# Reordering the tile-preparation steps of ScalarE and VectorE in the expert stages of a two-layer decoder trunk

## The chip, the cores and the metric

The kernel is one program on one core of a Trainium2 chip. The metric is the device time of one execution in microseconds (us). Besides it, one execution was recorded by the hardware profiler. In what follows PE is TensorE (the matmul engine; PEld are its weight loads), DVE is VectorE, ACT is ScalarE, POOL is GpSimd and SP is the engine that issues most DMAs (SPq is its queue in the trace). L1012 is line 1012 of the kernel's file.

## The reference

Two layers (`DEPTH = 2`) over 512 tokens of width 1024. Each has a mixer (sliding-window attention beside a convolution module) and then an expert retrieval, which is where the change lies:

```
def peer(h, w_query, sub_keys, u_tab, v_tab):
    q = (xt @ w_query).reshape(T, N_RET_HEADS, 2, HALF_KEY)
    s = jnp.einsum('thpd,hpnd->thpn', q, sub_keys)
    s_half, i_half = lax.top_k(s, TOPK_HALF)
    ...
    top_s, pos = lax.top_k(cand_s, TOPK)
    ids = jnp.take_along_axis(cand_i, pos, axis=-1)
    gates = jax.nn.softmax(top_s, axis=-1)
    ...
        a = jax.nn.gelu(jnp.einsum('chkd,cd->chk', u_tab[idc], xc).astype(jnp.float32), approximate=False)
        coef = (gc * a).astype(xc.dtype)
        return jnp.einsum('chk,chkd->cd', coef, v_tab[idc])
```

The two `top_k` steps pick 16 of 128 keys twice, and then 16 of the 16 x 16 pairs. `u_tab` and `v_tab` have 16384 rows of 1024 for each layer; a token uses 128 of them (8 heads, 16 each).

## The kernel before

For 384 of the 512 tokens the expert part is done densely. `peer_u` and `peer_v` are each read whole, as 128 tiles of 128 x 1024 f32 (512 KB), out of `stream`. The **U stage** multiplies all tiles of `peer_u` with the tokens and writes gelu of the result to a scratch in HBM. While it runs, DVE first finds the top 16 (the routing part, 28 tiles), and then builds one-hot matrices for groups of 8 tokens, from which PE makes the matrix of gates: 48 groups, spread over tiles 33 to 116 (`group_tile(g) = 33 + g*85//48`). The **W stage** multiplies gates and gelus into coefficients (`coef`) and accumulates, over the 128 tiles of `peer_v`, the coefficients times the tile in PSUM. The other 128 tokens are done sparsely: POOL gathers rows (`gbuf`, four slots), DVE forms dot products in the U stage (`dot`, L1741) and adds weighted rows in the W stage (`weigh`, L1914).

Each f32 tile is multiplied in three passes: a rounded high part times a high part (8 matmuls), and then two f16 cross terms (16 matmuls). So every tile has to be prepared in three steps after its load into one of four slots:

- **high**: ACT rounds `raw` to `w_hi` (`high_at`, L1000, and `high_in`, L1007). It waits for the load.
- **low**: DVE computes `w16[:, s, 0]`, the remainder (`u_low`, L1716, in the U stage; `weight_low`, L1935, in the W stage). It waits for high of the same tile. POOL does it for four tiles of the U stage (L559, L562).
- **half word**: ACT scales `w_hi` to f16, `w16[:, s, 1]` (`half_word`, L1012). It waits for low of the same tile, since `w16` lies over `raw`.

PE's first pass over a tile (L667 in the U stage, L924 in the W stage) needs high; its second (L670 and L671, L927 and L928) needs the half word. PE's `tile_done` frees the slot, and SP then issues the load of the tile four later (L458). SP's queue also holds the reads of gelus and gates (`load_cg`, L505 and L507).

In the W stage the coefficients of a tile are prepared in the same manner: `mix(k)` on DVE (L1922 and L1923) forms `coef`, `coef_high(k)` on ACT (L1264 and L1265) makes `cf16[1]` and `cf_hi`, and `mixed_low(k)` on DVE (L1929) makes `cf16[0]` and waits for `coef_high(k)`. PE's first pass over tile k waits for `mixed_low(k)`.

The order of work on each engine is written out by hand, and every engine works its list strictly in order. In the loop of the W stage, ACT's list for a step k is coef_high(k+1), high(k+2), half word(k+1); DVE's (`w_step`) is weight_low(k+1), mixed_low(k+1), mix(k+2), weigh(k). After every eighth step DVE also reduces one row block for the next layer (`w_row`, L1355). In the U stage, `u_tile(u)` on ACT is high(u+2), half word(u+1), and then gelu of tile u (L1256), which waits for PE's tile u, with the DMA that stores it. Behind it come two copies of a group's result (`stage`, L1288), where tile u has a group. DVE's list in this stage is: all lows up to one tile beyond the group's tile, then the group's four one-hot operations (L1895 to L1900), then two or three `dot`s. Of the 47 steps from one group to the next, 36 are two tiles wide, so that two lows stand back to back ahead of the group, and 11 are one tile wide.

Of the kernel before, what the change touches and what calls it, by code (L numbers as in the profile page):

```python
# [79 lines left out]
I_U = 84  # L80
I_W = I_U + NKEYS
NT = I_W + NKEYS
# [89 lines left out]
def build_trunk(nc, stream, u_rows, ada, params_d, keys_d, con_d, x_d, c_d, pos_d, c_scr, g_scr, out_d):  # L172
    with ExitStack() as ctx:
# [792 lines left out]
        def _(act):  # L966
# [25 lines left out]
            with act.Fori(0, DEPTH) as l:  # L992
                def read_no(i):

                    return l * (NE // 2) + i // 2 + 2

                def high_at(i):
                    act.wait_ge(loaded[i % 4], (l * (NT // 4) + i // 4 + 1) * 16)
                    if I_QRY <= i < NT:
                        nc.scalar.mul(w_hi[:, i % 4], raw[:, i % 4], W_UP).then_inc(hi_done, 1)  # L1000
                    else:
                        nc.scalar.copy(w_hi[:, i % 4], raw[:, i % 4]).then_inc(hi_done, 1)

                def high_in(s, i0, r):

                    act.wait_ge(loaded[s], (l * (NT // 4) + r + i0 // 4 + 1) * 16)
                    nc.scalar.mul(w_hi[:, s], raw[:, s], W_UP).then_inc(hi_done, 1)  # L1007

                def half_word(s, g):

                    act.wait_ge(lo_done, g + 5)
                    nc.scalar.mul(w16[:, s, 1], w_hi[:, s].bitcast(F32), X_DOWN).then_inc(w16_done, 1)  # L1012

                def half_word_at(i):

                    half_word(i % 4, l * NT + i)
# [66 lines left out]
                for i in range(I_Q + C):  # L1083
# [10 lines left out]
                    else:  # L1094
                        k = i - I_K if i < I_V else i - I_Q + 2
# [152 lines left out]

                def u_tile(u):

                    high_at(I_U + u + 2)
                    half_word_at(I_U + u + 1)
                    b = u % 2
                    act.wait_ge(g_st[b], (l * (NKEYS // 2) + u // 2) * 16 + 16)
                    act.wait_ge(tile_done, l * NT + I_U + u + 5)
                    nc.scalar.activation(g_out[:, b], ps[:, b, 0:ND], ACT.Gelu).then_inc(bank_read[b], 1)  # L1256
                    act.wait_ge(bank_read[b], read_no(I_U + u))
                    act.dma_start(g_scr[u], g_out[:, b]).then_inc(g_st[b], 16)

                def coef_high(s, r):  # L1260

                    act.wait_ge(tile_done, l * NT + I_W + 4 * r + s + 1)
                    act.wait_ge(cg_free, l * (NKEYS + 4) + 4 * r + s + 5)
                    nc.scalar.mul(cf16[s][:, 1], coef[:, s % 2], X_DOWN)  # L1264
                    nc.scalar.mul(cf_hi[s][:], coef[:, s % 2], X_DOWN).then_inc(cf_hid, 1)  # L1265

                u = 0
                while u < EXP_TILE:
                    u_tile(u)
                    u += 1  # L1270
                act.wait_ge(g_exp, 2 * l + 1)
                nc.scalar.activation(t16[:], t16[:], ACT.Exp).then_inc(g_exp, 1)
                while u < U_ROUTE:
                    u_tile(u)
                    u += 1
                g = 0
                while u < NKEYS:
                    if u == NKEYS - 1:
                        coef_high(0, 0)
                    u_tile(u)  # L1280
                    while g < GROUPS and group_tile(g) == u:
                        hb = g // HALF_GROUPS
                        if g % HALF_GROUPS == 0:
                            act.wait_ge(c_st, (l * STORED + max(hb - 1, 0)) * 16 * PARTS + 64)
                        for q in range(2):
                            n, tok = 2 * g + q, (GROUP * g + 4 * q) % HALF
                            act.wait_ge(c_mm, l * 2 * GROUPS + n + 5)
                            nc.scalar.mul(stage[:, hb % 2, :, tok:tok + 4].rearrange("i j t -> i t j"),  # L1288
                                          ps[:, 2 + n % 4].rearrange("i (t j) -> i t j", t=4), X_UP / GATE_UP).then_inc(c_ev, 1)
                        g += 1  # L1290
                        if g == GROUPS:
                            nc.scalar.copy(st[:, 0, 4], st[:, 0, 3]).then_inc(cg_free, 4)
                    u += 1
# [6 lines left out]
                with act.Fori(0, NKEYS // 4 - 1) as r:  # L1300
                    for s in range(4):
                        coef_high((s + 1) % 4, r + (s + 1) // 4)
                        high_in((s + 2) % 4, I_W + s + 2, r)
                        half_word((s + 1) % 4, l * NT + I_W + 4 * r + s + 1)
                for s in range(4):
                    if s < 3:
                        coef_high(s + 1, NKEYS // 4 - 1)
                    if s < 2:
                        high_at(I_W + NKEYS - 4 + s + 2)
                    if s < 3:  # L1310
                        half_word_at(NT - 4 + s + 1)
                high_at(NT)
                root_table()
                high_at(NT + 1)
# [6 lines left out]
        def _(dve):  # L1321
# [85 lines left out]
            with dve.Fori(0, DEPTH) as l:  # L1407
# [501 lines left out]
                def weigh(k, r):  # L1909

                    at_k = dve.snap(4 * r + k)
                    dve.wait_ge(row_in[k % 4], (l * (2 * P // SLOTS) + P // SLOTS + r + k // 4 + 1) * 16)
                    dve.wait_ge(row_used, l * 2 * P + P + 4 * r + k + 4)
                    nc.vector.scalar_tensor_tensor(out=y_sp[:], in0=gbuf[:, k % 4], scalar=a_sp[:, bass.ds(at_k, 1)],  # L1914
                                                   in1=y_sp[:], op0=ALU.mult, op1=ALU.add).then_inc(row_used, 1)

                def mix(k, r):

                    dve.wait_ge(cf_ready, l * NKEYS + 4 * r + k + 3)
                    dve.wait_ge(cg_in[k % 4], (l * (NKEYS // 4) + r + k // 4) * 32 + 32)  # L1920
                    j = dve.snap(4 * r + k)
                    nc.vector.tensor_tensor(coef[:, k % 2, 0:NS], cg[:, k % 4, 0:NS], cg[:, k % 4, NS:2 * NS], ALU.mult)  # L1922
                    nc.vector.tensor_tensor(coef[:, k % 2, NS:].rearrange("i (b t) -> i b t", b=2), stage[:, :, bass.ds(j, 1)].rearrange("i b o t -> i (b o) t"),  # L1923
                                            cg[:, k % 4, 2 * NS:].rearrange("i (b t) -> i b t", b=2), ALU.mult).then_inc(cg_free, 1)

                def mixed_low(k, r):

                    dve.wait_ge(cf_hid, l * NKEYS + 4 * r + k + 1)
                    nc.vector.scalar_tensor_tensor(out=cf16[k % 4][:, 0], in0=cf_hi[k % 4][:].bitcast(F32), scalar=-1.0 / X_DOWN,  # L1929
                                                   in1=coef[:, k % 2], op0=ALU.mult, op1=ALU.add).then_inc(cf_ready, 1)  # L1930

                def weight_low(k, r):

                    dve.wait_ge(hi_done, l * NT + I_W + 4 * r + k + 1)
                    nc.vector.scalar_tensor_tensor(out=w16[:, k % 4, 0], in0=raw[:, k % 4], scalar=W_UP,  # L1935
                                                   in1=w_hi[:, k % 4].bitcast(F32), op0=ALU.mult,
                                                   op1=ALU.subtract).then_inc(lo_done, 1)

                def w_step(k, r, left=2):

                    if left >= 1:
                        weight_low(k + 1, r)
                        mixed_low(k + 1, r)
                    if left >= 2:
                        mix(k + 2, r)
                    weigh(k, r)

                mix(0, 0)
                mix(1, 0)
# [22 lines left out]
                with dve.Fori(0, 3) as r:  # L1972
                    for k in range(32):
                        w_step(k, 8 * r)
                        if k % 8 == 5:
                            w_row(k // 8, r)
                    w_rows_kept(r)
                for k in range(32):
                    w_step(k, 24, 31 - k)
                    if k % 8 == 5:  # L1980
                        w_row(k // 8, 3)
# [81 lines left out]
```

## Time and profile before

| | |
|---|---|
| median of three runs | 3492.45 us (3484.65 to 3499.15) |
| profiled execution, its own time | 3492.45 us |
| profiled execution, span of the trace | 3490.6 us |
| PE busy (matmuls) | 3327.6 us, 95% |
| DVE busy | 2992.5 us, 86% |
| ACT busy | 2174.9 us, 62% |
| POOL busy | 1342.2 us, 38% |
| first layer: routing part of the U stage, groups, W stage | 640 to 781, 781 to 1174, 1223 to 1742 us |

Busy time is the union of an engine's instructions; waiting isn't busy. Matmuls overlap one another (one takes 0.33 us and the next starts 0.16 us later), so PE's busy time says that it had work, not how much. The two layers show the same pattern, so stages are read in the first and doubled.

### The profile page before, as it was taken

To read this page: it belongs to the slowest core of one execution; us is meant where nothing else is said; L and a number is where in the kernel's file an instruction comes from. 1 tells how busy PE (TensorE), PEld (TensorE's weight loads), DVE (VectorE), ACT (ScalarE), POOL (GpSimd) and SP (SyncE) were. 2 spreads that over 40 slices of the span, in tenths; PEclk is the share of its full clock that TensorE was granted. 3 is DMA by queue.
4 is the path that set the end of the run, shared out by engine and by line. 5 is a ranking of instruction groups with operands and counts; after the bars stand their busy time and mean duration, and the time that the engine had idled before them with its cause. 6 is when DMAs were issued, how large, how long until landed. Compare 5 with 4: busy or idle time off the path is not lost.

```text
span 3490.6 us, 63120 instructions
## 1 busy us (share of the span) xinstructions
PE 3327.6 (95%) x19278; PEld 2440.7 (70%) x19278; DVE 2992.5 (86%) x6039; ACT 2174.9 (62%) x3118; POOL 1342.2 (38%) x1126
## 2 busy tenths in 40 slices
PE   6999999999999999999999999999999999999999
PEld 5767775667777766767777677666677776676776
DVE  6899877998888788888869997799988886888888
ACT  3574435567777666767646724455677776766666
POOL 0000017306565555556500000371265564556663
PEclk9999999999999999999999999999999999999999
DMA  5312273459999999999922123535699999999998
GB/s 199 103 61 67 90 265 97 157 189 318 363 360 349 334 340 354 360 348 351 332 84 89 55 85 121 216 110 182 224 337 354 356 343 326 355 355 335 358 342 288
DMA packets 421669, 868.89 MB, mean 249 GB/s; under 512 B 167824, under 2 KB 233360, under 8 KB 421008
## 3 DMA queue, kind: packets, MB, share of 16 engines
q1 hardware_dynamic: 310512, 544.87, 46.5%
q0 software_dynamic: 73728, 268.47, 21.1%
q10 hardware_dynamic: 37152, 52.45, 4.1%
q8 instruction: 102, 1.67, 0.2%
q14 instruction: 175, 1.43, 0.1%
HBM read 774.41 MB, written 85.98 MB: 246 GB/s over the span
## 4 chain that ended last, share of the span: by engine, by line
PE 39%; issue 26%; DVE 15%; POOL 10%; DMA 6%; ACT 3%; POOLq 0%; DVEq 0%; ACTq 0%; SPq 0%
PE ps L927 8%; PE ps L928 8%; PE ps L924 7%; POOL gbuf L586 5%; POOL spare L600 4%; DMA raw<-stream 4%; PE ps L636 3%; PE ps L638 3%; PE ps L637 3%; DVE yT L1507 3%; DVE i L1753 2%; DVE v L1749 1%; DVE S_ring L1759 1%; PE ps L670 1%; PE ps L671 1%
## 5 line engine op out<-in xcount | busy, mean ns | idle before, releaser
L670 PE MATMUL ps<-h,w 128*128 128x384 f16 (+1 forms) x2272 | 756.6, 334 | 31.0 <-ACT w L1012 30.7
L600 POOL TENSOR_TENSOR spare<-spare 128x1 f32<-128x1 f32 x504 | 415.4, 824 | 893.8 <-DVE a_sp L1741 485.7
L671 PE MATMUL ps<-h,w 128*128 128x384 f16 (+1 forms) x2272 | 753.7, 333 | 0.0
L927 PE MATMUL ps<-cf,w 128*128 128x384 f16 x2032 | 666.3, 329 | 12.9 <-ACT w L1012 12.6
L928 PE MATMUL ps<-cf,w 128*128 128x384 f16 x2032 | 663.3, 327 | 0.0
L1012 ACT ACTIVATE w<-w_hi 128x1024 f16<-128x1024 f32 x544 | 568.6, 1045 | 137.7 <-DVE w L1716 107.8
L667 PE MATMUL ps<-h_hi,w_hi 128*128 128x384 f32 (+1 forms) x2272 | 489.8, 357 | 0.0
L1007 ACT ACTIVATE w_hi<-raw 128x1024 fp32r<-128x1024 f32 x248 | 261.8, 1056 | 302.3 <-DMA raw<-stream 302.1
L924 PE MATMUL ps<-cf_hi,w_hi 128*128 128x384 f32 x2032 | 429.1, 353 | 15.1 <-DVE cf L1929 15.1
L667 PEld LDWEIGHTS ps<-h_hi,w_hi 128*128 128x128 f32 x2272 | 395.9, 189 | 17.5 <-issue 0.3
L1000 ACT ACTIVATE w_hi<-raw 128x1024 fp32r<-128x1024 f32 x296 | 313.6, 1059 | 144.6 <-DMA raw<-stream 104.0
L586 POOL DMA_INDIRECT gbuf<-stream,ids_v x256 | 373.7, 1460 | 38.4 <-POOL spare L600 1.8
L670 PEld LDWEIGHTS ps<-h,w 128*128 128x128 f16 x2272 | 222.6, 98 | 225.3 <-ACT w L1012 48.4
L1935 DVE SCALAR_TENSOR_TENSOR w<-raw,w_hi 128x1024 f16<-128x1024 f32 x256 | 313.1, 1223 | 76.5 <-ACT w_hi L1007 63.5
L1716 DVE SCALAR_TENSOR_TENSOR w<-raw,w_hi 128x1024 f16<-128x1024 f32 x248 | 300.3, 1220 | 90.4 <-ACT w_hi L1000 90.1
L924 PEld LDWEIGHTS ps<-cf_hi,w_hi 128*128 128x128 f32 x2032 | 353.8, 189 | 34.0 <-issue 18.1
L586 POOL DMA_INDIRECT gbuf<-u_rows,ids_u x256 | 352.7, 1378 | 41.7 <-POOL spare L600 9.5
L570 POOL TENSOR_TENSOR spare<-spare 128x1 f32<-128x1 f32 x2 | 0.4, 194 | 926.1 <-DVE w_lo L1412 926.1
L1741 DVE CUSTOM_DVE_ANT_1 gbuf<-gbuf,h_tok 128x1024 f32<-128x1024 f32 x256 | 304.5, 1221 | 46.8 <-DMA gbuf<-u_rows,ids_u 46.8
L1914 DVE SCALAR_TENSOR_TENSOR y_sp<-gbuf,a_sp,y_sp 128x1024 f32<-128x1024 f32 x256 | 327.6, 1280 | 4.3 <-DMA gbuf<-stream,ids_v 4.2
L1507 DVE SCALAR_TENSOR_TENSOR yT<-uT,lp,yT 128x512 f32<-128x512 f32 x480 | 327.6, 746 | 0.0
L671 PEld LDWEIGHTS ps<-h,w 128*128 128x128 f16 x2272 | 223.8, 99 | 140.3 <-issue 2.1
(286 smaller groups left out, 6243.7 us busy)
## 6 DMA issues: line engine op xcount, KB each, us to landing
raw<-stream SPq DMA_DIRECT2D x682, 512.0 KB, 5.3
gelu_scratch<-g_out ACTq DMA_DIRECT2D x256, 192.0 KB, 5.9
cg<-gelu_scratch SPq DMA_DIRECT2D x256, 192.0 KB, 6.6
c_scratch<-stage SPq DMA_DIRECT2D x128, 256.0 KB
cg<-c_scratch SPq DMA_DIRECT2D x256, 128.0 KB, 5.3
qT<-ada SPq DMA_DIRECT2D x32, 512.0 KB, 6.1
cgate<-ada SPq DMA_DIRECT2D x32, 512.0 KB, 5.3
w_rows<-ada SPq DMA_DIRECT2D x32, 512.0 KB, 6.2
```

What stands on the lines that cost most here:

```text
L586: nc.gpsimd.indirect_dma_start(out=gbuf[:, n % SLOTS], out_offset=None, in_=table, in_offset=bass.IndirectOffsetOnAxis(ap=ids[:, k:k + 1], ...
L600: nc.gpsimd.tensor_tensor(spare[:, 16:17], spare[:, 17:18], spare[:, 18:19], ALU.add).then_inc(room, 1)
L667: nc.tensor.matmul(ps[:, b, 0:n], w_hi[:, s, c], h_hi[:, c, t0:T], start=c == 0, stop=False)
L670: nc.tensor.matmul(ps[:, b, 0:n], w16[:, s, 0, c], h16[:, c, 1, t0:T], start=False, stop=False)
L671: mm = nc.tensor.matmul(ps[:, b, 0:n], w16[:, s, 1, c], h16[:, c, 0, t0:T], start=False, stop=c == C - 1)
L924: nc.tensor.matmul(ps[:, c, P:T], w_hi[:, s, c], cf_hi[s][:], start=first, stop=False)
L927: nc.tensor.matmul(ps[:, c, P:T], w16[:, s, 0, c], cf16[s][:, 1], start=False, stop=False)
L928: mm = nc.tensor.matmul(ps[:, c, P:T], w16[:, s, 1, c], cf16[s][:, 0], start=False, stop=False)
L1000: nc.scalar.mul(w_hi[:, i % 4], raw[:, i % 4], W_UP).then_inc(hi_done, 1)
L1012: nc.scalar.mul(w16[:, s, 1], w_hi[:, s].bitcast(F32), X_DOWN).then_inc(w16_done, 1)
L1507: ins = nc.vector.scalar_tensor_tensor(out=yT[:, c], in0=uT[:, c, k:k + T], scalar=weight, in1=yT[:, c], op0=ALU.mult, op1=ALU.add)
L1914: nc.vector.scalar_tensor_tensor(out=y_sp[:], in0=gbuf[:, k % 4], scalar=a_sp[:, bass.ds(at_k, 1)], in1=y_sp[:], op0=ALU.mult, op1=ALU.add ...
```

## The change

ACT and DVE get another order of the same operations. Nothing is added or removed. In the U stage (and in the peeled tail of the W stage) ACT does the half word ahead of the next high. In the loop of the W stage ACT does so as well, and DVE's step is turned round: mix(k+2), weigh(k), mixed_low(k+1), weight_low(k+1).

```diff
                 def u_tile(u):
 
+                    half_word_at(I_U + u + 1)
                     high_at(I_U + u + 2)
-                    half_word_at(I_U + u + 1)
                     b = u % 2
...
                 with act.Fori(0, NKEYS // 4 - 1) as r:
                     for s in range(4):
                         coef_high((s + 1) % 4, r + (s + 1) // 4)
+                        half_word((s + 1) % 4, l * NT + I_W + 4 * r + s + 1)
                         high_in((s + 2) % 4, I_W + s + 2, r)
-                        half_word((s + 1) % 4, l * NT + I_W + 4 * r + s + 1)
                 for s in range(4):
                     if s < 3:
                         coef_high(s + 1, NKEYS // 4 - 1)
+                        half_word_at(NT - 4 + s + 1)
                     if s < 2:
                         high_at(I_W + NKEYS - 4 + s + 2)
-                    if s < 3:
-                        half_word_at(NT - 4 + s + 1)
...
                 def w_step(k, r, left=2):
 
-                    if left >= 1:
-                        weight_low(k + 1, r)
-                        mixed_low(k + 1, r)
                     if left >= 2:
                         mix(k + 2, r)
                     weigh(k, r)
+                    if left >= 1:
+                        mixed_low(k + 1, r)
+                        weight_low(k + 1, r)
```

## Rows read from the trace of the kernel before

**Rows 1.** The page, busy time of each engine over the whole execution.

```profile
PE 3327.6 (95%) x19278; PEld 2440.7 (70%) x19278; DVE 2992.5 (86%) x6039; ACT 2174.9 (62%) x3118; POOL 1342.2 (38%) x1126
```

**Rows 2.** Windows of layer one; busy us, clock, DMA share, GB/s stand last.

```profile
640.00:781.49 141.49, 133.18 (x780) 94.44 (x778) 136.85 (x486) 84.33 (x101) 19.93 (x16) 0.99 0.57 189
781.49:1173.63 392.14, 384.12 (x2751) 283.73 (x2750) 337.95 (x494) 292.38 (x344) 238.94 (x222) 1.00 0.97 344
1230.89:1729.00 498.11, 491.15 (x2917) 350.67 (x2918) 434.68 (x646) 344.90 (x489) 300.60 (x244) 1.00 1.02 350
```

**Rows 3.** Waits, whole execution: us in total, times, longest us.

```profile
PE ps L670 <- ACT w L1012: 30.7, 34, 2.4
...
PE ps L927 <- ACT w L1012: 12.6, 20, 1.8
```

**Rows 4.** Timeline of the W stage, one step (start us, us; idle before in brackets).

```profile
1401.07 1.06 ACT L1007 ACTIVATE w_hi<-raw 128x1024 fp32r<-128x1024 f32 x1 [3.01 <-DMA raw<-stream]
1401.09 0.33 SPq L458 DMA_DIRECT2D raw<-stream  x1
1402.03 1.04 ACT L1012 ACTIVATE w<-w_hi 128x1024 f16<-128x1024 f32 x1
...
1402.98 0.51 ACT L1264 ACTIVATE cf<-coef 128x384 f16<-128x384 f32 x1
...
1403.13 0.34 PE L927 MATMUL ps<-cf,w 128*128 128x384 f16 x1 [0.82 <-ACT w L1012]
...
1403.39 0.51 ACT L1265 ACTIVATE cf_hi<-coef 128x384 fp32r<-128x384 f32 x1
...
1403.94 0.56 DVE L1929 SCALAR_TENSOR_TENSOR cf<-cf_hi,coef 128x384 f16<-128x384 f32 x1 [0.55 <-ACT cf_hi L1265]
...
1404.41 0.42 DVE L1922 TENSOR_TENSOR coef<-cg 128x256 f32<-128x256 f32 x1
...
1404.95 1.28 DVE L1914 SCALAR_TENSOR_TENSOR y_sp<-gbuf,a_sp,y_sp 128x1024 f32<-128x1024 f32 x1
...
1405.61 1.68 PE L924 MATMUL ps<-cf_hi,w_hi 128*128 128x384 f32 x8
...
1406.14 1.22 DVE L1935 SCALAR_TENSOR_TENSOR w<-raw,w_hi 128x1024 f16<-128x1024 f32 x1
...
1408.85 1.06 ACT L1007 ACTIVATE w_hi<-raw 128x1024 fp32r<-128x1024 f32 x1 [1.62 <-DMA raw<-stream]
...
1409.60 1.69 PE L924 MATMUL ps<-cf_hi,w_hi 128*128 128x384 f32 x8
```

**Rows 5.** Timeline of the W stage, a half word that waited for its low.

```profile
1235.75 1.22 DVE L1935 SCALAR_TENSOR_TENSOR w<-raw,w_hi 128x1024 f16<-128x1024 f32 x1
...
1237.00 1.06 ACT L1012 ACTIVATE w<-w_hi 128x1024 f16<-128x1024 f32 x1 [0.44 <-DVE w L1935]
```

**Rows 6.** PE in the W stage, first passes over tiles 1 and 124.

```profile
1230.89 2.02 PE L924 MATMUL ps<-cf_hi,w_hi 128*128 128x384 f32 x8 [3.20 <-DVE cf L1929]
...
1734.69 1.69 PE L924 MATMUL ps<-cf_hi,w_hi 128*128 128x384 f32 x8
```

**Rows 7.** The row blocks of `w_row`, by tile: ns least, median, most.

```profile
L1355 DVE CUSTOM_DVE_ANT_0 w_rows<-w_rows,cact x32: 1217/1218/1222, 1253.9 to 3471.9; 128x1024 f32<-128x1024 f32 x32
```

**Rows 8.** DVE in the U stage: the first pair of lows, one between, the last.

```profile
793.85 2.35 DVE L1716 SCALAR_TENSOR_TENSOR w<-raw,w_hi 128x1024 f16<-128x1024 f32 x2
...
968.72 1.22 DVE L1716 SCALAR_TENSOR_TENSOR w<-raw,w_hi 128x1024 f16<-128x1024 f32 x1
970.27 1.23 DVE L1716 SCALAR_TENSOR_TENSOR w<-raw,w_hi 128x1024 f16<-128x1024 f32 x1 [0.33 <-ACT w_hi L1000]
...
1171.36 2.36 DVE L1716 SCALAR_TENSOR_TENSOR w<-raw,w_hi 128x1024 f16<-128x1024 f32 x2
```

**Rows 9.** ACT at the entry of the W stage, waiting for the last stores.

```profile
1228.91 0.19 ACT L1299 COPY st<-st 128x4 f32<-128x4 f32 x1 [3.78 <-DMA gelu_scratch<-g_out]
```

**Rows 10.** A window of the second W stage in which PE waited most.

```profile
3210.00:3220.00 10.00, 7.81 (x46) 5.07 (x45) 4.71 (x7) 5.66 (x9) 3.15 (x4) 1.00 1.06 380
```

## The prediction

> **What bounds the kernel now.** The page comes first. PE is busy for 95% of the span, DVE for 86%, ACT for 62% [rows 1]: by that PE sets the time, and a new order on ACT and DVE should matter only if it makes PE wait more or less than now. The windows by stage come next. In the W stage PE is busy for 491 of 498 us, among the groups of the U stage for 384 of 392 us, both at clock 1.00, with the DMA engines at a share of about 1.0 [rows 2]. Third, the waits: what stops PE there is mostly the half word, 30.7 us in the U stages and 12.6 us in the W stages [rows 3]. The timeline shows one such stop. ACT stands 3.01 us at high(k+2), whose load is late; the half word that PE needs is behind it in ACT's list, and PE loses 0.82 us [rows 4]. That is the wait which the new order removes.
>
> So PE has almost no slack that could hide a loss. PE's own pace for a tile of the W stage is 1409.60 - 1405.61 = 3.99 us [rows 4]. With all stops it is (1734.69 - 1230.89)/123 = 4.096 us from tile 1 to tile 124 [rows 6]. The question is whether ACT and DVE together still deliver a tile every 4.1 us. For that the engines' sums (345 and 435 us of 498 [rows 2]) aren't enough. One has to walk around the loop that the waits between the two engines form.
>
> **The W stage.** Before, weight_low(k+1) is the first thing that DVE does in its step, and needs only high(k+1). After, DVE does it last, behind mixed_low(k+1), which waits for coef_high(k+1). On ACT coef_high(k+1) stands behind high(k+1), and high(k+2) now stands behind half word(k+1), which waits for weight_low(k+1). These waits close a ring that nothing can run ahead of: weight_low(k+1), half word(k+1), high(k+2), coef_high(k+2), mixed_low(k+2), weight_low(k+2). One turn is one tile. Its terms, each by the distance to the next start on the same engine, or by the whole duration where another engine waits for it:
>
> - weight_low whole 1.22, and 0.03 until ACT starts: 1235.75 + 1.22 = 1236.97 against 1237.00 [rows 5]
> - half word, L1012, 1402.98 - 1402.03 = 0.95; high, L1007, 1402.03 - 1401.07 = 0.96 [rows 4]
> - coef_high: 1403.39 - 1402.98 = 0.41 and L1265 whole, 0.51; 0.04 until DVE starts (1403.90 to 1403.94) [rows 4]
> - mixed_low 1404.41 - 1403.94 = 0.47 [rows 4]
>
> The sum is 4.59 us a tile, 0.494 us over 4.096. In the old order no such ring exists: coef_high(k+1) and high(k+2) did not wait for this low, and DVE made the low early. There are 126 turns (tiles 1 to 127) in each of two layers: 252 x 0.494 = 124.5 us.
>
> What else lies in a turn is covered. mix(k+2) and weigh(k) take 0.54 and 1.19 us [rows 4]; DVE does them while ACT does half word, high and coef_high, 2.83 us. The row block behind every eighth step (1.22 us [rows 7]) brings DVE's own path from the start of weight_low to 1.14 + 1.2 + 0.54 + 1.19 = 4.07 us, against 4.12 us until mixed_low may start: just hidden, and 0.1 us each for 32 of them if it isn't. PE's first pass needs mixed_low, its second the half word; PE has 4.0 us of work in 4.59 and idles some 0.6 us a tile ahead of L927. A load is issued when PE has finished a tile, and landed 7.7 us later where DMA was crowded (1401.09, the high that waited for it at 1408.85 [rows 4]). After, that load has two and a half turns, over 10 us, and DMA moves the same bytes in more time. So late loads stop being the limit. SP's queue waits for PE and for mix only, and mix comes no later within a step; POOL's gathers wait for weigh, which DVE now does earlier in its step. Neither adds a term. For the bounds of the ring: without any delay between engines it is 4.52 (252 x 0.424 = 107 us), and with 0.1 us more at both hand-overs 4.79 (175 us).
>
> PE may be worse off than by its wait if its clock falls. In the window where PE was busy for 7.81 of 10 us, the granted clock stayed 1.00, the level of 2.4 GHz [rows 10]. With 4.0 of 4.59 us PE would be busier than that, so I take no clock loss. The Trainium skill (TensorE: Matmul & The Clock Gate, A second HAM failure mode) says that short, frequent pauses between groups of matmuls can make the clock go back and forth. By that rule the sum would be larger (a rival below); that window speaks against it.
>
> **The U stage, groups.** For 36 of 47 groups two lows stand back to back on DVE. Before, both highs are usually there, or the second comes from ACT as soon as its load lands: the two lows start 1.14 us apart in the first and the last pair, 1.55 us in one between [rows 8]. After, high(t+1) stands behind half word(t) on ACT, and that waits for low(t). The second low can't start before 1.22 + 0.03 + 0.95 + 1.06 + 0.04 = 3.30 us after the first, and DVE, which has the group's one-hots and its dots next in its list, stands for 2.16 us. Its busy time in this stretch is 338 of 392 us [rows 2], so it has 54 us of room and is asked for 36 x 2.16 = 78 us. Lower bound, if all its other waits (late rows, late loads) vanish in this: 338 + 78 - 392 = 24 us. Upper bound, if they all stay: each pair's distance raised to 3.30 where it is shorter; over all 36 pairs, 13 of which have 1.14, that is 44 us. PE gets its group later by as much, as it waits for one_j and its fellows in order. With DMA less crowded some waits go; I take the middle, 34 us, and twice that for two layers, 68 us. The bound below both is 0, if I misjudge who waits and the old slack takes it.
>
> In the routing part DVE is busy for 137 of 141 us [rows 2] and lows are spread, one in about every 4 us; the next low comes after high is ready. There ACT waits for low in either order. I count 0. In the tail after the last group lows are single: 0 too.
>
> **The entry of the W stage.** The half word of W tile 0 waits for DVE's first low; high(1) and gelu of tile 127 now come behind it, so high's 0.96 us is in front of the gelu whose store ACT then awaits (3.78 us [rows 9]). After that the first turn of the ring adds coef_high to half word, some 2 us more than now. 3 us a layer, 6 us; between 2 and 10.
>
> **Sum.** 124.5 + 68 + 6 = 198.5 us. The profiled execution took 3492.45 us, which is also the median: 3691 us.
>
> **Rivals.**
>
> - *The U stage hides its part.* The ring of the W stage holds, but DVE's room or PE's lead over the groups takes the 2.16 us stops: 3492.45 + 124.5 + 6 = 3623. For: DVE idles 54 us there. Against: 78 is more.
> - *Faster: PE's stops behind late loads go.* The new order takes away exactly the stop in [rows 4]. If all of them went, 30.7 + 12.6 us [rows 3]: 3449 us. It decides if a turn of the ring costs under 4.1 us, which needs half a microsecond less than the rows give: coef_high (0.92) would have to lie outside it.
> - *No change.* ACT is at 62% and has room, as busy shares suggest; a gain at late loads and small losses elsewhere cancel. 3492, if the ring has slack that I don't see. The Trainium skill (Perfetto Trace Analysis, Identifying the Most-Contended Engine) tells one to optimize the engine with the most occupancy first; read alone it would say that ACT's order is free. The ring speaks against it.
> - *The clock falls.* If PE ran half its W tiles at the lower level, 1.2 GHz, the pace would be (4.0 + 8.0)/2 = 6.0 us: 252 x 1.9 = 480 us, in all about 4050.
>
> **How the numbers follow.** Forecast 0.80, U stage hidden 0.08, clock 0.04, no change 0.03, faster 0.05. The likeliest gives 3691. Its bounds are 3492.45 + 107 + 2 x 24 + 2 = 3649 and 3492.45 + 175 + 88 + 10 = 3765. Down to the case of the hidden U stage, with the low end of its ring, it is 3492.45 + 107 + 2 = 3601; with a little taken off for the small chance of that corner, 3608. The range 3608 to 3765 leaves out the faster, unchanged and clock cases (0.12) and a little of the tails. A change of under 0.5%, 17 us, can't be told from none: faster 0.05, same 0.03, slower 0.92.
>
> **What would show it.** Right: the pace of L924 in the W stage 4.6 us; ahead of L927 a wait of about 0.6 us in nearly every tile, put down to L1012; ACT's waits for the load at L1007 (now most of its idle time) nearly gone, and instead L1012 waiting for L1935 and L1929 for L1265; DMA share near 0.9. In the U stage L1716 waits about 2.1 us for L1000 in three groups of four, PE waits at L895 for L1900, and the stretch of the groups grows from 392 to about 426 us. Wrong: a pace under 4.2 us (some part of the ring overlaps), a clock under 0.95 in the W stage, or a stretch of the groups under 400 us.

## The result and the profile after

The changed kernel takes 3700.9 us (median of 4 runs, 3698.55 to 3706.06), the kernel before in the same session 3495.8 us: 205 us more, a ratio of 1.0594 with a 95% interval of 1.0566 to 1.0622. The forecast was 3691 us, 198.5 us more.

The page of the changed kernel, busy time of each engine and its share of a span of 3697.6 us, against [rows 1]:

```profile
PE 3378.1 (91%) x19278; PEld 2439.2 (66%) x19278; DVE 2995.0 (81%) x6039; ACT 2179.2 (59%) x3118; POOL 1029.0 (28%) x1126
```

The number of instructions is the same and ACT and DVE are as long at work as before; every share has fallen. So the 207 us between the two spans are waiting, not work. (The records of PE and POOL have also changed in length, 50 us more and 313 us less, for the same instructions.) The windows say where the waiting is; they have the columns of [rows 2] and stand for the same stretches (routing part with the lows ahead of the first group, groups, W stage up to tile 126):

```profile
784.78:1205.75 420.97, 388.01 (x2746) 280.73 (x2745) 338.42 (x494) 297.44 (x343) 218.70 (x222) 1.00 0.92 319
1264.84:1838.31 573.47, 516.75 (x2952) 357.36 (x2953) 438.90 (x649) 348.15 (x492) 161.37 (x246) 0.99 0.94 308
640.00:784.78 144.78, 136.03 (x794) 95.96 (x793) 136.25 (x480) 81.41 (x101) 20.11 (x17) 0.99 0.56 191
```

The groups take 421 us instead of 392. The W stage's window ends with the start of PE's pass over tile 124; from tile 1 to there it was 503.8 us [rows 6] and is now 573.5 us. The clock stays at the level of 2.4 GHz (0.99) although PE now waits in every tile, and DMA has become less crowded, not more.

What ACT, DVE and PE waited for, over the whole execution of the changed kernel (us, times, longest):

```profile
ACT w L1012 <- DVE w L1934: 472.3, 256, 6.3
ACT w L1012 <- DVE w L1715: 281.0, 230, 3.7
DVE cf L1928 <- ACT cf_hi L1265: 256.7, 220, 3.3
DVE w L1715 <- ACT w_hi L1000: 185.2, 98, 3.2
...
PE ps L927 <- ACT w L1012: 100.2, 236, 0.5
...
PE ps L895 <- DVE gated_lo L1899: 66.3, 61, 2.1
```

ACT waits for DVE's low (DVE's lines have moved up by one) and DVE waits for ACT's `cf_hi`: each for the other, in nearly every tile. ACT's waits for late loads at L1007 are no longer in the list; PE's stop ahead of L927, 20 times before [rows 3], is there 236 times. One turn in the middle of the W stage, from one low to the next:

```profile
1503.07 1.22 DVE L1934 SCALAR_TENSOR_TENSOR w<-raw,w_hi 128x1024 f16<-128x1024 f32 x1
...
1504.32 1.06 ACT L1012 ACTIVATE w<-w_hi 128x1024 f16<-128x1024 f32 x1 [1.76 <-DVE w L1934]
...
1505.28 1.04 ACT L1007 ACTIVATE w_hi<-raw 128x1024 fp32r<-128x1024 f32 x1
1505.43 0.34 PE L927 MATMUL ps<-cf,w 128*128 128x384 f16 x1 [0.42 <-ACT w L1012]
...
1506.23 0.51 ACT L1264 ACTIVATE cf<-coef 128x384 f16<-128x384 f32 x1
...
1506.64 0.51 ACT L1265 ACTIVATE cf_hi<-coef 128x384 fp32r<-128x384 f32 x1
...
1507.18 0.56 DVE L1928 SCALAR_TENSOR_TENSOR cf<-cf_hi,coef 128x384 f16<-128x384 f32 x1 [1.16 <-ACT cf_hi L1265]
...
1507.66 1.22 DVE L1934 SCALAR_TENSOR_TENSOR w<-raw,w_hi 128x1024 f16<-128x1024 f32 x1
```

These are the terms of the forecast ring in their order, and 1507.66 - 1503.07 = 4.59 us is their sum. There is one kind of place where a turn is longer. DVE's loop in the W stage has 32 steps; at its turn (tiles 33 and 65 of each layer) DVE stands without any wait that the profile shows, and ACT's next half word waits for it:

```profile
1408.04 0.16 DVE L1969 COPY mv<-macc 128x4 f32 x1
1408.15 1.06 ACT L1012 ACTIVATE w<-w_hi 128x1024 f16<-128x1024 f32 x1 [1.76 <-DVE w L1934]
...
1413.61 0.42 DVE L1921 TENSOR_TENSOR coef<-cg 128x256 f32<-128x256 f32 x1 [5.41 <-issue]
...
1417.11 1.06 ACT L1012 ACTIVATE w<-w_hi 128x1024 f16<-128x1024 f32 x1 [6.12 <-DVE w L1934]
```

Between the two half words lie 8.96 us instead of 4.59.

In the U stage a pair of lows ahead of a group, as in [rows 8]:

```profile
1163.89 1.22 DVE L1715 SCALAR_TENSOR_TENSOR w<-raw,w_hi 128x1024 f16<-128x1024 f32 x1
1167.19 1.23 DVE L1715 SCALAR_TENSOR_TENSOR w<-raw,w_hi 128x1024 f16<-128x1024 f32 x1 [2.07 <-ACT w_hi L1000]
1168.33 0.68 DVE L1894 TENSOR_TENSOR one_j<-numbers,ij 128x1024 f16<-128x1024 f16 x1
```

The lows start 3.30 us apart. All 36 pairs of the first layer lie between 3.28 and 4.31 us, where they lay between 1.14 and 4.40 us before. What DVE waited for in the stretch of the first layer's groups, before and after:

```profile
DVE w L1716 <- ACT w_hi L1000: 35.7, 24, 3.2
DVE gbuf L1741 <- DMA gbuf<-u_rows,ids_u: 20.3, 13, 3.3
...
DVE w L1715 <- ACT w_hi L1000: 78.6, 37, 3.1
DVE gbuf L1740 <- DMA gbuf<-u_rows,ids_u: 5.9, 6, 1.8
```

Lows also stand close together ahead of the first group. Three follow one another there, and in the routing part two lie near each other, 2.27 us before and 3.29 us after:

```profile
677.52 1.23 DVE L1715 SCALAR_TENSOR_TENSOR w<-raw,w_hi 128x1024 f16<-128x1024 f32 x1 [0.93 <-ACT w_hi L1000]
...
780.34 1.23 DVE L1715 SCALAR_TENSOR_TENSOR w<-raw,w_hi 128x1024 f16<-128x1024 f32 x1 [2.07 <-ACT w_hi L1000]
783.64 1.23 DVE L1715 SCALAR_TENSOR_TENSOR w<-raw,w_hi 128x1024 f16<-128x1024 f32 x1 [2.07 <-ACT w_hi L1000]
```

At the end of the W stage PE's first matmul over tile 127 (L936), before and after:

```profile
1746.71 0.47 PE L936 MATMUL ps<-cf_hi,w_hi 128*128 128x384 f32 x1
...
1854.19 0.44 PE L936 MATMUL ps<-cf_hi,w_hi 128*128 128x384 f32 x1 [1.81 <-ACT w L1012]
```

The step from tile 126 to 127 takes 6.70 us instead of 4.01. In the last tile PE does all three passes together and waits for the half word before the first of them, so here it can't do its first pass while the half word is made.

Added up by places read in both traces, after less before, first and second layer:

| stretch | forecast | measured |
|---|---|---|
| first low of the U stage to the first group | 0 | 4.1 + 4.2 |
| groups, first to last | 34 + 34 | 28.8 + 28.5 |
| last group to W tile 0 | 0 | -0.1 + 0.8 |
| W tile 0 to tile 1 | 3 + 3 | 1.9 - 0.6 |
| W tile 1 to tile 126 (the forecast: to 127) | 62 + 62 | 70.8 + 64.4 |
| W tile 126 to tile 127 | in the row above, 0.5 + 0.5 | 2.7 + 2.7 |
| the rest of the kernel | 0 | -1.3 |
| sum | 198.5 | 207 |

### The profile page after: what moved, and what is told of

Read it like the earlier page. It is cut to its first block, busy times and chain, and to the rows that moved or that the text cites. A ratio compares the mean times of both kernels' runs of the same rounds, so it can differ in the third digit from the quotient of the medians.

```text
span 3697.6 us, 63120 instructions
## 1 busy us (share of the span) xinstructions
PE 3378.1 (91%) x19278; PEld 2439.2 (66%) x19278; DVE 2995.0 (81%) x6039; ACT 2179.2 (59%) x3118; POOL 1029.0 (28%) x1126
## 4 chain that ended last, share of the span: by engine, by line
issue 59%; POOL 14%; DVE 11%; ACT 10%; PE 3%; DMA 1%; ACTq 1%; DVEq 1%; POOLq 0%; SPq 0%
DVE w L1934 6%; POOL gbuf L586 5%; ACT w_hi L1007 5%; POOL spare L600 4%; ACT cf_hi L1265 2%; POOL raw L559 2%; ACT cf L1264 2%; POOL w L562 2%; DVE y_sp L1913 1%; DVE w_rows L1354 1%; PE ps L667 1%; DMA gbuf<-u_rows,ids_u 1%; PE ps L670 1%; PE ps L671 1%; POOL h L575 1%
## 5 line engine op out<-in xcount | busy, mean ns | idle before, releaser
L927 PE MATMUL ps<-cf,w 128*128 128x384 f16 x2032 | 666.7, 329 | 100.3 <-ACT w L1012 100.2
L600 POOL TENSOR_TENSOR spare<-spare 128x1 f32<-128x1 f32 x504 | 218.5, 434 | 1400.0 <-DVE y_sp L1913 814.3
L924 PE MATMUL ps<-cf_hi,w_hi 128*128 128x384 f32 x2032 | 435.4, 357 | 27.4 <-DVE cf L1928 27.0
L927 PEld LDWEIGHTS ps<-cf,w 128*128 128x128 f16 x2032 | 199.4, 98 | 295.5 <-ACT w L1012 176.1
L924 PEld LDWEIGHTS ps<-cf_hi,w_hi 128*128 128x128 f32 x2032 | 359.2, 191 | 46.9 <-issue 30.1
L1928 DVE SCALAR_TENSOR_TENSOR cf<-cf_hi,coef 128x384 f16<-128x384 f32 x256 | 142.8, 558 | 257.3 <-ACT cf_hi L1265 256.7
L586 POOL DMA_INDIRECT gbuf<-u_rows,ids_u x256 | 338.3, 1321 | 41.9 <-POOL spare L600 13.1
L1000 ACT ACTIVATE w_hi<-raw 128x1024 fp32r<-128x1024 f32 x296 | 309.5, 1046 | 11.3 <-DMA raw<-stream 10.8
L586 POOL DMA_INDIRECT gbuf<-stream,ids_v x256 | 273.2, 1067 | 38.8 <-issue 3.1
```

The source lines that it names most:

```text
L586: nc.gpsimd.indirect_dma_start(out=gbuf[:, n % SLOTS], out_offset=None, in_=table, in_offset=bass.IndirectOffsetOnAxis(ap=ids[:, k:k + 1], ...
L600: nc.gpsimd.tensor_tensor(spare[:, 16:17], spare[:, 17:18], spare[:, 18:19], ALU.add).then_inc(room, 1)
L924: nc.tensor.matmul(ps[:, c, P:T], w_hi[:, s, c], cf_hi[s][:], start=first, stop=False)
L927: nc.tensor.matmul(ps[:, c, P:T], w16[:, s, 0, c], cf16[s][:, 1], start=False, stop=False)
```

## The experiments

All times are medians; "before" is the kernel before, run on the same chip in the same session. A ratio and its interval are worked out from the single runs; it isn't the quotient of the two medians and differs from it by up to 0.2%. The pace of the W stage is read in each trace as the time from PE's first pass over tile 1 to that over tile 126, over 125. The kernel before has 4.09 and 4.14 us in its two layers, the changed one 4.66 and 4.65.

**1. One half of the W stage's change: DVE's order alone.**

```diff
                 def w_step(k, r, left=2):
-                    if left >= 1:
-                        weight_low(k + 1, r)
-                        mixed_low(k + 1, r)
                     if left >= 2:
                         mix(k + 2, r)
                     weigh(k, r)
+                    if left >= 1:
+                        mixed_low(k + 1, r)
+                        weight_low(k + 1, r)
```

> The kernel before with DVE's new order in the W stage alone; ACT keeps its order. Theory (the ring of waits between ACT and DVE sets the pace): with high(k+2) still ahead of half word(k+1) on ACT, high and its 0.96 us lie outside the ring, which becomes low 1.22 + 0.03 + half word 0.95 + coef_high 0.92 + 0.04 + mixed_low 0.47 = 3.63 us, under PE's 3.99. So W pace 4.0 to 4.15 us and the time within 0.5% of before, 3480 to 3515 us, the upper end if DVE's stop at the turn of its loop (5.4 us after the change) shows. Rival (the low made late on DVE is itself the cost, whatever ACT does): W pace 4.5 us or more and some 100 to 140 us more than before.

Measured 3501.06 us against 3501.83, ratio 1.0005 (0.9987 to 1.0023). PE's first passes over tiles 1 and 126 of the first layer:

```profile
1236.01 1.66 PE L924 MATMUL ps<-cf_hi,w_hi 128*128 128x384 f32 x8
...
1755.08 1.69 PE L924 MATMUL ps<-cf_hi,w_hi 128*128 128x384 f32 x8
```

That is (1755.08 - 1236.01)/125 = 4.15 us (4.11 in the second layer). A low at the end of DVE's step costs nothing by itself.

**2. The other half: ACT's order in the W stage alone.**

```diff
                         coef_high((s + 1) % 4, r + (s + 1) // 4)
+                        half_word((s + 1) % 4, l * NT + I_W + 4 * r + s + 1)
                         high_in((s + 2) % 4, I_W + s + 2, r)
-                        half_word((s + 1) % 4, l * NT + I_W + 4 * r + s + 1)
```

(and the same in the peeled tail)

> The kernel before with ACT's new order in the W stage alone; DVE keeps its order, and the U stage is as before. Theory (the ring): weight_low(k+2) needs only high(k+2), so the ring is low 1.22 + 0.03 + half word 0.95 + high 1.06 + 0.04 = 3.30 us, under 3.99. W pace 4.0 to 4.1 us, and as the half word no longer stands behind a late load, PE's waits at L927 (12.6 us before) shrink: 0 to 25 us faster than before, 3465 to 3500 us. Rival (the half word ahead of high is the cost, as every later high comes a microsecond late): W pace over 4.4 us, over 75 us more than before.

Measured 3486.82 us against 3501.83, ratio 0.9968 (0.9954 to 0.9983). A half word and the late high behind it, in this kernel's trace:

```profile
1500.53 1.06 ACT L1012 ACTIVATE w<-w_hi 128x1024 f16<-128x1024 f32 x1 [0.51 <-DVE w L1934]
...
1503.08 1.06 ACT L1007 ACTIVATE w_hi<-raw 128x1024 fp32r<-128x1024 f32 x1 [1.49 <-DMA raw<-stream]
```

The load is still late, but the half word that PE needs is already made; PE's stop ahead of L927 is gone from the trace altogether (its stops ahead of L924 are 20.1 us instead of 15.1), and the pace is 4.05 and 4.08 us. This half is a small gain.

**3. Both halves in the W stage, the U stage as before.** The edit is 1 and 2 together.

> The changed kernel with the U stage's order put back: both new orders in the W stage alone. Theory (the two costs add up, and in the W stage neither half costs anything alone, as the runs with one half each took 3501 and 3487 us): the whole ring is there, W pace 4.59 plus the loop turns, 135 to 145 us more than before. Rival (the W stage's loss is partly carried over from a U stage that ends late): under 110 us.

Measured 3638.05 us against 3504.14, ratio 1.0398 (1.0369 to 1.0427), 134 us more by the medians and 139 by the ratio, at the lower end of the 135 to 145 that were expected; pace 4.66 and 4.65 us. So 0 and -15 us make +134 together: it is the combination that costs. This is what the ring says, and what no price put on either half alone could give.

**4. The U stage alone.**

```diff
                 def u_tile(u):
+                    half_word_at(I_U + u + 1)
                     high_at(I_U + u + 2)
-                    half_word_at(I_U + u + 1)
```

> The kernel before with ACT's new order in the U stage alone. Theory: each of the 36 pairs of lows of a layer is stretched to 3.30 us, the stretch of the groups grows by 28 us and the part ahead of it by 4 us, in each layer: 60 to 70 us more than before, 3555 to 3566 us. Rival (the U stage's loss after the change came from the W stage through DMA or the slot order, or the other way round): under 40 us. Together with what the W part alone costs, by theory some 140 us, the sum should be the 205 us of the whole change.

Measured 3567.78 us against 3501.83, ratio 1.0183 (1.0157 to 1.0210), 66 us more, 2 us above the expected range. The stretch of the groups is 425.9 and 426.0 us in this trace. 66 + 134 = 200 us, against 205 for the whole: within the intervals (some 10 us each way) the two stages' costs add up.

**5. The changed kernel with one pair of calls exchanged.** DVE's low stays at the end of its step, but no longer behind `mixed_low`.

```diff
                     if left >= 1:
-                        mixed_low(k + 1, r)
                         weight_low(k + 1, r)
+                        mixed_low(k + 1, r)
```

> The changed kernel with one pair of calls exchanged: DVE's step is mix(k+2), weigh(k), weight_low(k+1), mixed_low(k+1). The low is still at the end of the step, and ACT keeps its new order. Theory (the ring goes through coef_high and mixed_low only because the low stands behind mixed_low): the ring shrinks to 3.30 us, the W pace returns to 4.0 to 4.15 us, and the time to that of the U part alone, 3550 to 3575 us. Rival (a low late in DVE's step, or DVE's loop turn, is the cost): stays above 3660 us.

Measured 3554.3 us against 3501.83, ratio 1.0159 (1.0133 to 1.0186): 52 us more than before, and nearly 150 less than the changed kernel. What is left is the U stage's 66 us less the gain of experiment 2. A step of this kernel:

```profile
1505.86 1.23 DVE L1934 SCALAR_TENSOR_TENSOR w<-raw,w_hi 128x1024 f16<-128x1024 f32 x1 [1.89 <-ACT w_hi L1007]
...
1507.00 0.55 DVE L1928 SCALAR_TENSOR_TENSOR cf<-cf_hi,coef 128x384 f16<-128x384 f32 x1
```

The low waits for its high alone, which came 1.89 us late with its load, and `mixed_low` follows without a wait. `coef_high` isn't in a ring any more; pace 4.08 and 4.07 us.

**6 and 7. A term of the ring made longer, after and before.** `coef_high` gets one more ACT operation, a copy into an unused buffer, for every tile but the first.

```diff
                     nc.scalar.mul(cf16[s][:, 1], coef[:, s % 2], X_DOWN)
+                    if not isinstance(r, int) or r or s:
+                        nc.scalar.mul(extra[:, s], coef[:, s % 2], X_DOWN)
                     nc.scalar.mul(cf_hi[s][:], coef[:, s % 2], X_DOWN).then_inc(cf_hid, 1)
```

> The changed kernel with one more ACT operation in coef_high: a second copy of L1264 (128 x 384, f16 out) into an unused buffer, 127 times a layer. What it writes isn't used. Theory (every ACT operation of coef_high lies in a ring that sets the pace): W pace 4.59 + 0.41 = 5.00 us and 254 x 0.41 = 104 us more than the changed kernel, some 3805 us. Rival (the pace is set elsewhere, by DMA, PE or DVE's own work): under 30 us more, since ACT is busy for 62% of the time at most.

> The kernel before with the same extra ACT operation in coef_high. Theory: before, ACT's list of a step (2.74 us without waits) isn't in a ring as long as PE's 3.99 us, so 0.41 us more is hidden: 0 to 15 us more than before, 3490 to 3510 us. Rival (ACT's work in the W stage is always on the path): 100 us more.

In the changed kernel: 3799.97 us against 3499.73, ratio 1.0861 (1.0823 to 1.0899), 99 us more than the 3700.9 of the changed kernel in its own session (95 if each is set against the kernel before of its own session). In the kernel before: 3506.77 us, ratio 1.0021 (1.0001 to 1.0041), 7 us. Two half words in the first of them (this file's lines are one to three further down):

```profile
1599.35 1.06 ACT L1013 ACTIVATE w<-w_hi 128x1024 f16<-128x1024 f32 x1 [1.76 <-DVE w L1937]
...
1601.68 0.51 ACT L1267 ACTIVATE extra<-coef 128x384 f16<-128x384 f32 x1
...
1604.36 1.06 ACT L1013 ACTIVATE w<-w_hi 128x1024 f16<-128x1024 f32 x1 [1.76 <-DVE w L1937]
```

5.01 us from one to the next: 4.59 and the 0.41 us of the new operation. That it is 99 us and not the 104 expected comes from the turns of DVE's loop (above, and experiment 8), which are 5 us shorter here in all four. The same operation costs 95 to 99 us in the one order and 7 us (interval 0 to 14) in the other, on an engine that is busy for 60% of the time in the one and 65% in the other.

**8. The turn of DVE's loop.** The changed kernel with DVE's loop in the W stage written out.

```diff
-                with dve.Fori(0, 3) as r:
+                for r in range(3):
                     for k in range(32):
                         w_step(k, 8 * r)
```

> The changed kernel with DVE's loop of 3 x 32 steps in the W stage written out (the same instructions, no turn of the loop). Theory (at each of the turns that show in the trace DVE stands 5.4 us for no wait that the profile shows, and since the ring has no slack 4.4 us of it reach PE, 17.5 us in all): 10 to 20 us faster than the changed kernel, 3680 to 3690 us, no step of L924 above 6 us at tiles 33 and 65. Rival (the stop belongs to the place in the code and not to the turn, such as code that has to be read in either case): within 5 us of the changed kernel, and stops at these or other tiles.

Measured 3684.74 us (3683.2 to 3685.43), 16 us less than the 3700.9 of the changed kernel in its own session; its ratio to before is 1.0531 (1.0495 to 1.0568). First passes over tiles 1 and 126:

```profile
1266.97 2.28 PE L924 MATMUL ps<-cf_hi,w_hi 128*128 128x384 f32 x6 [4.05 <-DVE cf L1928]
...
1840.79 1.69 PE L924 MATMUL ps<-cf_hi,w_hi 128*128 128x384 f32 x8
```

573.82/125 = 4.591 us: without the turns the pace is the ring's sum to the hundredth. From tile 1 to 126 the changed kernel takes 582.65 and 581.42 us in its two layers and this one 573.82 and 573.81, 16.4 us less in all. The distances between half words at the four turns of the changed kernel are 8.96, 9.13, 8.39 and 8.46 us; less 4 x 4.59 that is 16.6 us. In the trace the stops are gone. What DVE does in these 5 us the profile doesn't show; that it belongs to the turn of the loop is shown.

**9 to 12. What is better than before.** 9 restricts the U stage's new order to tiles where no pair of lows ahead of a group is affected; 10 and 11 keep the gain of experiment 2 and add to it; 12 puts 10 and 11 together. All have ACT's new order in the W stage; 10 to 12 have the U stage as before.

Variant 9, in the U stage, against the kernel before (DVE as before):

```diff
-                    high_at(I_U + u + 2)
-                    half_word_at(I_U + u + 1)
+                    pair = any(group_tile(g) == u + 1 and (g == 0 or group_tile(g - 1) < u) for g in range(GROUPS))
+                    if pair:
+                        high_at(I_U + u + 2)
+                        half_word_at(I_U + u + 1)
+                    else:
+                        half_word_at(I_U + u + 1)
+                        high_at(I_U + u + 2)
```

> The kernel before with ACT's new order in the W stage, and in the U stage only for those tiles where no pair of lows stands on both sides of the high; for the 36 pairs high(t+1) keeps its place ahead of half word(t). DVE as before. Theory: no ring is lengthened, and half words no longer wait behind late loads where that costs PE time: 5 to 40 us faster than before, 3450 to 3490 us. Rival (PE's own pace and DMA leave nothing to win, since waits at L670 and L927 only move): within 0.3% of before.

> ACT's new order in the W stage alone, as in the run that was 0.3% faster than before, and DVE's loop of the W stage written out. Theory: with DVE's old order the ring is 3.30 us and some of the stop at the loop turn still reaches PE (steps of 6 to 7 us at tiles 33 or 65 in the trace of that run): 2 to 10 us faster than ACT's order alone, 0.4 to 0.6% faster than before. Rival: the turns are absorbed, no difference to ACT's order alone (0.3%).

> ACT's new order in the W stage, the old one in the U stage, and DVE's step mix(k+2), weigh(k), weight_low(k+1), mixed_low(k+1). Theory: the same short ring of 3.30 us as with ACT's order alone; W pace 4.05 to 4.10 us, 0.1 to 0.5% faster than before. Rival (DVE's old order gives the low more lead, and that lead is worth something): no faster than before.

> Both versions that were faster than before put together: ACT's new order in the W stage, DVE's step mix(k+2), weigh(k), weight_low(k+1), mixed_low(k+1), and DVE's loop of the W stage written out; the U stage as before. Theory: loop turns no longer reach PE, W pace 4.02 to 4.06 us, 0.7 to 1.0% faster than before. Rival (each of the two takes the same stalls away): 0.65% as each alone.

| kernel | time | before | ratio and interval |
|---|---|---|---|
| 9, U stage by tile | 3489.09 | 3499.73 | 0.9966 (0.9947 to 0.9985) |
| 10, DVE's loop written out | 3479.14 | 3504.14 | 0.9935 (0.9915 to 0.9955) |
| 11, the low ahead of `mixed_low`, both behind `weigh` | 3473.16 | 3504.14 | 0.9933 (0.9909 to 0.9957) |
| 12, 10 and 11 together | 3477.25 | 3501.87 | 0.9932 (0.9913 to 0.9951) |

9 is no better than experiment 2 alone (0.9968), so no gain of the U stage's new order shows. It isn't free of harm, though: the close lows ahead of the first group are still stretched, and in its trace the stretch from the first low to the first group is 2.7 us longer in each layer than before, so a gain of some 5 us elsewhere could be hidden. Versions 10 and 11 are each 0.65% faster than before, more than was expected of either (0.4 to 0.6% and 0.1 to 0.5%), and together no more than each: the expectation of 0.7 to 1.0% failed at its lower edge, and the rival, that both take away the same stalls, fits. How much of 11's gain over experiment 2 comes from the loop turn isn't settled; its pace is 4.04 and 4.07 us, with longest steps at tiles 33 and 65 of 5.7 to 6.6 us. In 10 and 12 the longest steps lie elsewhere, at late loads such as this one of version 10:

```profile
1502.41 1.06 ACT L1007 ACTIVATE w_hi<-raw 128x1024 fp32r<-128x1024 f32 x1 [4.75 <-DMA raw<-stream]
```

## Why the forecast came out

- **The W ring, 4.59 us a tile.** Right in its size (4.59 in the trace, 4.591 as a mean where the loop is written out) and in its cause: it needs both halves (experiments 1 to 3), it goes through `coef_high` and `mixed_low` (5), and it passes on in full what is added to a term (6), which the old order hides (7). DVE's `mix`, `weigh` and row blocks were covered, as worked out.
- **The loop turn was missed.** The stretch to tile 126 cost 135 us. The ring alone would be 250 x 0.494 = 123.5; the other 16.4 us come from four turns of DVE's loop. Since the forecast took the old mean, 4.096 for both layers, and the second layer's was 4.14, some 5 us went the other way. The trace of before had the stop too:

```profile
PE ps L924 <- DVE cf L1929: 15.1, 7, 3.4
...
DVE w L1935 <- issue: 10.4, 5, 4.6
```

The second row is the stop: 2.1, 3.2 and 4.6 us at three of the four turns. Of the first, 11.3 us are at the entries of the two W stages and 3.8 us at three turns, where PE lost 0.5, 0.6 and 2.8 us. That first row also corrects the prediction's reading that mostly the half word stops PE, as in the W stages 15.1 us is more than the 12.6 ahead of L927. I had not asked what the turn would cost once DVE had no lead.
- **The last tile was priced as a turn like the others.** The step from tile 126 to 127 was counted as 0.494 us more in each layer and was 2.7 us more, since PE waits there for the half word ahead of all its passes.
- **The pairs in the U stage.** The distance of 3.30 us was right in nearly every pair. The stretch grew by 28.8 and 28.5 us, within 24 to 44 and nearer the lower bound than the middle that I took: in the first layer DVE's waits for gathered rows fell from 20.3 to 5.9 us, so most of its other waits did vanish in the new one. All its waits there were 56.0 us and are 84.5, which is 28.5 us more.
- **The lows ahead of the first group.** The forecast counted 0 for the routing part, taking the lows to be some 4 us apart, and they cost 4.1 us a layer. 2.4 us of it are the three lows that follow one another, at distances of 3.3 us; before they were 1.14 and 3.06 us. The other 1.7 us are in the routing part proper: two of its lows were 2.27 us apart and are 3.29 now, and two others 3.69 and 4.24. The trace of experiment 4 has the same distances.
- **The entry.** Counted as 3 us a layer, it was 1.9 and -0.6. Too high; with one trace of each kernel its size isn't settled.
- **The clock.** It stayed at 0.99 to 1.00 with PE busy for 517 of 573 us and a stop in every tile, as [rows 10] let one expect. By the rule of the Trainium skill (TensorE: Matmul & The Clock Gate, A second HAM failure mode) short pauses could have made it go back and forth; in this kernel pauses of 0.4 us in each tile did not.
- **The stop ahead of L927** reads 0.42 us, not 0.6. The pace is 0.60 longer than PE's 3.99; the record of the matmul ahead of the stop reaches 0.17 us beyond where the next would have started, and hides the rest.
- **The rivals.** "The U stage hides its part" fell with experiment 4 (66 us). "Faster" described a true effect: it is the 0.3% of experiment 2. It was outweighed here because the other half of the change closes the ring. "The clock falls" fell with the granted clock of 0.99 to 1.00. "No change" fell with the result.

The misses are +16.4 (loop turns), +8.3 (ahead of the first group) and +4.4 (last tile) unforeseen, and -10.7 in the groups, -4.7 at the entry, -4.8 by the old pace and some -0.6 elsewhere. They add up to the 8.5 us between 198.5 and 207: they cancel in good part, and the closeness of 3691 to 3700.9 is partly luck.

## What to carry to other kernels

Where two engines work through lists in a fixed order and wait for each other, follow the waits until they come back to where they began, and add the durations around: that sum, not any engine's busy share, is the least time of a step. Each of two reorderings can be free or even a gain and the pair still close a ring (0, -15, +134 us here), so walk the ring again after every exchange. When a ring has no slack, stalls that the old slack swallowed (here a loop turn of 5 us) come back at full price.

## What the runs showed of the hardware

At each turn of DVE's loop of 32 steps, DVE stood for about 5 us with no wait shown ([5.41 <-issue] above; 4.9 to 5.6 us at the four turns), while in the kernel before it showed 2.1 to 4.6 us at three of the four turns and cost PE 3.8 us in all. With the same instructions written out the stop is gone. And where DMA was crowded, a slower consumer made it better: the tile loads of the W stage stopped being late and gathers were late less often (DMA share 0.94 instead of 1.02 in the W stage and 0.92 instead of 0.97 among the groups), so part of a new wait was paid for by old ones that ended.
